# Expert rows summed into the output inside the loop, and expert weights in runs of 8192 bytes

### What does this kernel compute?

```python
def _hier_moe(h, wg, bg, we, be, w_gate, w_up, w_down):
    pg = softmax(xt @ wg + bg);  gw, gi = lax.top_k(pg, 1)              # top-1 of 4 groups
    le = (xt @ we + be) of the chosen group
    ew, ei = lax.top_k(softmax(le), TOP_K);  ew = ew / sum(ew)          # top-2 of its 8 experts
    eid = gi * EXPERTS_PER_GROUP + ei;  cw = gw * ew
    ...
    hb = jax.nn.silu(xb @ w_gate[e]) * (xb @ w_up[e])                   # 1024 -> 512
    out = hb @ w_down[e]                                                # 512 -> 1024
    y = segment_sum(out[dest] * cw_s[:, None], tok_s)                   # two rows per token
x = x + _hier_moe(_rmsnorm(x, norm2_g), ...)
```

### What does the change do?

Two edits in one. First, the assignment rows go. x2 is stored to the output ahead of the loop; for each expert GpSimd gathers the output rows of its tokens (acc) with the same indices, adds them to the expert's rows and scatters the sum back to the output. The router's weight is multiplied into the hidden rows instead. The experts are taken in turn from the four groups (0, 8, 16, 24, 1, ...), so that four experts in a row share no token, and a gather of acc waits for the scatter of four experts before. The stage behind the loop is dropped, and the last expert's addition is done by VectorE. Second, a partition p holds the neighbouring weight rows p*k to p*k+k-1 instead of rows p, p+128, ...; a half of 1 MB is then one run of 8192 bytes per partition (before: runs of 2048 bytes for gate and up, 4096 for down). To match, the normalised rows and the hidden rows are written with their columns permuted (by_run). GpSimd's loop is unrolled, so it needs no index copies but in the overflow part.

```diff
+        def natural(ap, k):
+            return ap.rearrange("q (p k) -> q p k", k=k)
+
+        def by_run(ap, k):
+            return ap.rearrange("q (k p) -> q p k", k=k)
...
-            def expert_half(e, j):
+            def expert_of(n):
+                return n % NG * EPG + n // NG
+
+            def expert_half(e, j, m):
                 w, k = ((w_gate, 4), (w_up, 4), (w_down, 2))[j // 2]
-                src = expert_rows(w, e - 1 if j >= 4 else e)
+                src = expert_rows(w, e)
                 h = j % 2
-                m = place(e, j)
                 sp_.dma_start(raw[m].rearrange("p (k n) -> p k n", k=k),
-                              src[h * k * P:(h + 1) * k * P, :].rearrange("(k p) n -> p k n", p=P)
-                              ).then_inc(e_w[m], 16)
+                              src.rearrange("(p k) n -> p k n", p=P)[:, h * k:(h + 1) * k, :]).then_inc(e_w[m], 16)
...
+                sp_.wait_ge(x2_ready, 2 * t + 2)
+                sp_.dma_start(out_d[t * P:(t + 1) * P, :], x2[:, t, :]).then_inc(x2_stored, 16)
                 sp_.wait_ge(xn_ready, t + 1)
                 sp_.dma_start(xn_d[t * P:(t + 1) * P, :], xn[t % 2]).then_inc(xn_stored[t % 2], 16)
...
-            for t in range(NT):
-                if t >= 2:
-                    sp_.wait_ge(back_in[t - 2], 16 * TOPK)
-                for k in range(TOPK):
-                    r0 = k * T + t * P
-                    sp_.dma_start(back[TOPK * t + k], y_d[r0:r0 + P, :]).then_inc(back_in[t], 16)
...
+            def gather_acc(e):
+                if e >= NG:
+                    pool.wait_ge(y_stored[e % 2], 16 * ((e - NG) // 2 + 1))
+                gather(out_d, idx[:, e:e + 1], acc[e % 2], acc_in[e % 2])
...
+            for e in range(2, NE + 1):
+                pool.wait_ge(e_xps, 2 * e - 2)
+                gather_x(e)
+                d = e - 4
+                if d >= 0:
+                    pool.wait_ge(acc_in[d % 2], 16 * (d // 2 + 1))
+                    pool.wait_ge(e_y, d + 1)
+                    nc.gpsimd.tensor_tensor(yo[d % 2], yo[d % 2], acc[d % 2], ALU.add).then_inc(y_added, 1)
+                    pool.wait_ge(y_added, d + 1)
+                    scatter(idx[:, d:d + 1], d % 2, y_stored[d % 2])
+                    gather_acc(d + 2)
...
-            with pool.Fori(2, NE // 2) as i:
-                for b in range(2):
-                    e = 2 * i + b
-                    pool.wait_ge(e_xps, 2 * e - 2)
-                    gather(e, 4 * i + (2 * b - 7), b, e_x[b])
-                    pool.wait_ge(e_y, e - 3)
-                    scatter(2 * i + (b - 4), 4 * i + (2 * b - 6), b, y_stored[b])
...
-                nc.scalar.mul(xn[t % 2], x2[:, t, :], rs[:, t:t + 1]).then_inc(xn_scaled, 1)
+                nc.scalar.mul(by_run(xn[t % 2], KD), natural(x2[:, t, :], KD), rs[:, t:t + 1]).then_inc(xn_scaled, 1)
...
-                V.tensor_tensor(hb, sg, bank[1][:, :], ALU.mult).then_inc(e_hb, 1)
+                w_col = wslot[:, e - 1:e] if isinstance(e, int) else wslot[:, bass.ds(e - 1, 1)]
+                V.scalar_tensor_tensor(by_run(hb, KF), natural(sg, KF), w_col, natural(bank[1][:, :], KF), ALU.mult,
+                                       ALU.mult).then_inc(e_hb, 1)
...
+            def rows_added():
+                V.tensor_tensor(yo[1][:, 0:BANK], bank[5][:, :], acc[1][:, 0:BANK], ALU.add)
+                return V.tensor_tensor(yo[1][:, BANK:], bank[6][:, :], acc[1][:, BANK:], ALU.add)
...
-            for t in range(NT):
-                dve.wait_ge(back_in[t], 16 * TOPK)
-                for k in range(TOPK):
-                    last = V.scalar_tensor_tensor(x2[:, t, :], back[TOPK * t + k], wts[:, k, t:t + 1], x2[:, t, :],
-                                                  ALU.mult, ALU.add)
```

More of the change, by code:

```diff
@@ L97, in build @@
         xn_d = nc.dram_tensor("xn_scratch", [T, D], F32)[:, :]
-        y_d = nc.dram_tensor("assignment_rows", [TOPK * T, D], F32)[:, :]
         def next_place():
@@ L155, in build @@
         desc_i = sb("desc_i", [P, NE], I32)
+        turns_i = sb("turns_i", [P, NE], I32)
+        turns = sb("turns", [P, NE])
         desc = sb("desc", [P, NE])
         jrow = sb("jrow", [P, NOVF])
-        asg = sb("asg", [P, NBLK], I32)
-        asgc = sb("asgc", [P, 2, 1], I32)
-        asgf = sb("asgf", [P, TOPK, NT])
+        asgf = sb("asgf", [P, NT])
+        wslot = sb("wslot", [P, NBLK])
         wts = sb("wts", [P, TOPK, NT])
@@ L163, in build @@
         idx = sb("idx", [P, NBLK], I32)
-        idxc = sb("idxc", [P, 2, 1], I32)
+        idxc = sb("idxc", [P, 1], I32)
         tokid = sb("tokid", [P, NT], I32)
@@ L227, in build @@
         slot_hots = uc[:, :, :].rearrange("p a b -> p (a b)").rearrange("p (n s) -> p n s", s=P)
-        blk_hots = zAV[:, :, :].rearrange("p t c -> p (t c)")[:, 0:TOPK * NT * NBLK].rearrange(
-            "p (n b) -> p n b", b=NBLK)
+        blk_hots = hT[:, 6:8, :].rearrange("p k t -> p (k t)")[:, 0:TOPK * NT * 2 * NBLK].rearrange(
+            "p (n c b) -> p n c b", c=2, b=NBLK)
         count = sqs[:, 0:P]
         g2b = zAV[:, :, :].rearrange("p t c -> p (t c)")[:, 0:D]
-        back = [ring[:, n // 4, (n % 4) * D:(n % 4 + 1) * D] for n in range(16)]
+        acc = [late[:, b * D:(b + 1) * D] for b in range(2)]
+        g2p = uc[:, 1, :]
         bank = [ctx.enter_context(nc.psum_tensor(f"bank{i}", [P, BANK], F32)) for i in range(8)]
@@ L320, in build @@
         xn_ready = sem("xn_ready")
+        g2_ready = sem("g2_ready")
         xn_stored = [sem(f"xn_stored{b}") for b in range(2)]
@@ L342, in build @@
         (xn_scaled, e_xps, e_col, e_xh, e_xT, e_hi, e_lo, e_used, e_sg, e_hb, e_hps, e_hh, e_hT, e_y,
-         turn, o_w, o_x, o_xps, o_xT, o_gu, o_hT, o_down, o_y, o_stored, out_ready,
-         out_stored) = (sem(n) for n in (
+         turn, o_w, o_x, o_xps, o_xT, o_gu, o_hT, o_down, o_y, o_stored, o_acc,
+         y_added) = (sem(n) for n in (
              "xn_scaled", "e_xps", "e_col", "e_xh", "e_xT", "e_hi", "e_lo", "e_used", "e_sg", "e_hb",
              "e_hps", "e_hh", "e_hT", "e_y", "turn", "o_w", "o_x", "o_xps", "o_xT", "o_gu",
-             "o_hT", "o_down", "o_y", "o_stored", "out_ready", "out_stored"))
-        back_in = [sem(f"back_in{t}") for t in range(NT)]
+             "o_hT", "o_down", "o_y", "o_stored", "o_acc", "y_added"))
+        x2_stored = sem("x2_stored")
+        acc_in = [sem(f"acc_in{b}") for b in range(2)]
         block = ctx.enter_context(nc.Block())
@@ L426, in _ @@
             sp_.dma_start(wa2[:, :], a["gla_wa2"][0]).then_inc(c_late, 16)
-            sp_.dma_start(rw[:, :, 0:NG], rows(a["moe_wg"][0], 0, NG)).then_inc(c_late, 16)
-            sp_.dma_start(rw[:, :, NG:NR], rows(a["moe_we"][0], 0, NE)).then_inc(c_late, 16)
+            for w, c0, c1 in ((a["moe_wg"][0], 0, NG), (a["moe_we"][0], NG, NR)):
+                sp_.dma_start(rw[:, :, c0:c1], w.rearrange("(p k) n -> p k n", p=P)).then_inc(c_late, 16)
             sp_.wait_ge(wbd_zero, 1)
@@ L445, in expert_rows @@
                 return w[e] if isinstance(e, int) else w[bass.ds(e, 1)].rearrange("o r c -> (o r) c")
-            def expert_half(e, j):
+            def expert_of(n):
+                return n % NG * EPG + n // NG
+            def expert_half(e, j, m):
                 w, k = ((w_gate, 4), (w_up, 4), (w_down, 2))[j // 2]
-                src = expert_rows(w, e - 1 if j >= 4 else e)
+                src = expert_rows(w, e)
                 h = j % 2
-                m = place(e, j)
                 sp_.dma_start(raw[m].rearrange("p (k n) -> p k n", k=k),
-                              src[h * k * P:(h + 1) * k * P, :].rearrange("(k p) n -> p k n", p=P)
-                              ).then_inc(e_w[m], 16)
+                              src.rearrange("(p k) n -> p k n", p=P)[:, h * k:(h + 1) * k, :]).then_inc(e_w[m], 16)
             def expert_unit(m, e, s_):
-                k = KF if m == 2 else KD
-                sp_.dma_start(slots[m].rearrange("p (k n) -> p k n", k=k),
-                              expert_rows((w_gate, w_up, w_down)[m], e).rearrange("(k p) n -> p k n", p=P)
+                sp_.dma_start(slots[m], expert_rows((w_gate, w_up, w_down)[m], e).rearrange("(p k) n -> p (k n)", p=P)
                               ).then_inc(s_, 16)
@@ L474, in _ @@
                     for j in range(4):
-                        expert_half(0, j)
+                        expert_half(expert_of(0), j, j)
+                sp_.wait_ge(x2_ready, 2 * t + 2)
+                sp_.dma_start(out_d[t * P:(t + 1) * P, :], x2[:, t, :]).then_inc(x2_stored, 16)
                 sp_.wait_ge(xn_ready, t + 1)
@@ L478, in _ @@
             for j in range(4, 6):
-                expert_half(1, j)
+                expert_half(expert_of(0), j, j)
             for j in range(4):
                 sp_.wait_ge(e_used, nth(0, j))
-                expert_half(1, j)
-            with sp_.Fori(1, NE // 2) as i:
-                for b in range(2):
```

(134 more changed lines are left out.)

### What does the profiler show before the change?

How to read it: one execution, slowest core, us unless ns; L and a number is a source line. 1 busy time by engine, 2 the same in 40 slices (tenths; PEclk the granted TensorE clock), 3 DMA queues, 4 the chain that set the end, 5 groups by cost and what they waited for, 6 DMA issues and landing times.

```text
span 1138.2 us, 13545 instructions
## 1 busy us (share of the span) xinstructions
PE 1027.1 (90%) x4696; PEld 760.1 (67%) x4696; DVE 812.5 (71%) x899; ACT 617.5 (54%) x752; POOL 284.7 (25%) x257
## 2 busy tenths in 40 slices
PE   5999999999997999549999999999999999999940
PEld 3444755555555888537888888878778788787830
DVE  3243738568777554666898988988888888988936
ACT  3021733343543322306778787787877787777820
POOL 4000004224320322121322232334334343333100
PEclk8999999999998999659999999999999999999985
DMA  6702020000004001607999999999999999999938
GB/s 222 237 1 74 1 74 0 1 1 1 1 1 166 37 38 50 247 25 267 363 383 377 375 382 391 385 376 369 385 365 365 389 363 376 382 365 376 369 114 354
DMA packets 118992, 257.52 MB, mean 226 GB/s; under 512 B 19432, under 2 KB 21496, under 8 KB 118960
## 3 DMA queue, kind: packets, MB, share of 16 engines
q1 hardware_dynamic: 107408, 235.88, 56.8%
q0 software_dynamic: 9360, 17.03, 4.0%
q10 hardware_dynamic: 2192, 4.20, 1.0%
HBM read 248.97 MB, written 25.17 MB: 241 GB/s over the span
## 4 chain that ended last, share of the span: by engine, by line
PE 67%; DMA 17%; DVE 10%; ACT 4%; issue 1%; POOL 0%; SPq 0%; POOLq 0%; DVEq 0%; ACTq 0%
PE bank L1775 22%; DMA ring<-in_moe_w_gate_dram 12%; PE bank L1533 10%; PE bank L1785 9%; PE bank L1740 8%; PE bank L1525 7%; DVE w_lo L1280 3%; DMA ring<-assignment_rows 3%; ACT w_hi L887 3%; PE bank L1765 2%; DVE uc L1072 1%; PE bank L1719 1%; DMA g<-in_norm_g_dram 1%; DMA ring<-in_moe_w_up_dram 1%; DVE hT L993 1%
## 5 line engine op out<-in xcount | busy, mean ns | idle before, releaser
L1280 DVE TENSOR_TENSOR w_lo<-ring,w_hi 128x2048 fp32r<-128x2048 f32 x192 | 438.6, 2290 | 68.9 <-ACT w_hi L887 68.1
L887 ACT CAST w_hi<-ring 128x2048 fp32r<-128x2048 f32 x192 | 367.2, 1914 | 117.5 <-DMA ring<-in_moe_w_up_dram 55.2
L1775 PE MATMUL bank<-w_hi,x_hi 128*128 128x512 f32 x512 | 212.0, 414 | 8.0 <-DVE w_lo L1280 6.3
L1775 PE MATMUL bank<-w_hi,x_lo 128*128 128x512 f32 x512 | 202.2, 395 | 0.0
L1775 PE MATMUL bank<-w_lo,x_hi 128*128 128x512 f32 x512 | 201.2, 393 | 0.0
L1533 PE MATMUL bank<-ring,hT 128*128 128x512 f32 (+1 forms) x384 | 142.8, 529 | 1.0 <-ACT zAV L714 1.0
L1775 PEld LDWEIGHTS bank<-w_hi,x_hi 128*128 128x128 f32 x512 | 96.9, 189 | 32.6 <-DVE w_lo L1280 11.5
L1533 PEld LDWEIGHTS bank<-ring,hT 128*128 128x128 f32 x384 | 71.7, 190 | 63.2 <-issue 55.8
L1775 PEld LDWEIGHTS bank<-w_hi,x_lo 128*128 128x128 f32 x512 | 96.8, 189 | 22.0
L1775 PEld LDWEIGHTS bank<-w_lo,x_hi 128*128 128x128 f32 x512 | 97.3, 190 | 17.4
L1525 PE MATMUL bank<-hT,ring 128*128 128x512 f32 x192 | 85.0, 605 | 2.5 <-DVE hT L993 2.5
(11 more groups left out here) (306 smaller groups left out, 1388.3 us busy)
## 6 DMA issues: line engine op xcount, KB each, us to landing
ring<-in_moe_w_gate_dram SPq DMA_DIRECT2D x64, 1024.0 KB, 10.0
ring<-in_moe_w_up_dram SPq DMA_DIRECT2D x64, 1024.0 KB, 10.0
ring<-in_moe_w_down_dram SPq DMA_DIRECT2D x64, 1024.0 KB, 9.9
late<-in_x_dram SPq DMA_DIRECT2D x16, 512.0 KB, 7.4
ring<-assignment_rows SPq DMA_DIRECT2D x16, 512.0 KB, 6.0
ring<-in_w_in_dram SPq DMA_DIRECT2D x3, 2048.0 KB, 12.6
ring<-in_w_out_dram SPq DMA_DIRECT2D x2, 2048.0 KB, 8.3
xn_scratch<-zG SPq DMA_DIRECT2D x8, 512.0 KB, 2.7
```

Source lines behind the costliest of these rows:

```text
L887: nc.scalar.copy(w_hi[m][:, :], raw[m]).then_inc(e_hi, 1)
L1280: V.tensor_tensor(w_lo[m][:, :], raw[m], w_hi[m][:, :].bitcast(F32), ALU.subtract).then_inc(e_lo, 1)
L1775: last = M(bank[bk][:, :], l[b][:, xk], w[j][:, wk], start=(kk == 0 and n == 0), stop=(kk == KD - 1 and n == 2))
```

### What were the times without the change?

| | before |
|---|---|
| median of 3 runs | 1142.93 us |
| lowest and highest | 1140.14 and 1144.25 us |
| span of the profiled execution | 1138.2 us |
| own time of the profiled execution | not recorded beside its span |
| TensorE (PE) busy | 1027.1 us, 90% |
| VectorE (DVE) busy | 812.5 us, 71% |
| ScalarE (ACT) busy | 617.5 us, 54% |
| GpSimd (POOL) busy | 284.7 us, 25% |
| moved by DMA | 257.52 MB, mean 226 GB/s |
| chain that ended last | PE 67%, DMA 17%, DVE 10%, ACT 4% |

### What happened to the run time?

Change in run time: -0.47%.

| | before | after |
|---|---|---|
| median of 20 runs each | 1140.79 us | 1134.88 us |
| lowest and highest | 1137.11 and 1146.6 us | 1131.22 and 1139.17 us |
| span of the profiled execution | 1138.2 us | 1135.6 us |
| its own time | not recorded | 1137.41 us |

The ratio is 0.9953, with a 95% interval of 0.9938 to 0.9968: faster by about 6 us. Forecast was 1102 us, with a range that began at 1090 and ended at 1124. The time lies outside it. The profiled execution of the kernel after took 2.5 us more than its median, so the two spans differ by 2.6 us only.

What follows compares the result with a forecast made beforehand. The prediction took TensorE in the expert loop, with transfers only just keeping up, and a transfer-bound tail to bound the kernel: 1142.9 - 34 (tail) - 7 (loop) = 1102 us, range 1090 to 1124.

Steps and rivals of the forecast that it cites:

- Transfers only just keep up with TensorE: Expert loop: DMA engines full at 381 and 375 GB/s; nineteen experts take 18.28 us each, against a 17.78 us period.
- 0.27 MB more for each expert: Expert loop: reading back output rows raises an expert's transfers from 6.85 MB to 7.12 MB.
- The period of 17.78 us: Expert loop: chain through one expert repeats every 17.78 us (539.23 to 556.99) while TensorE has no gap.
- the 6%: Expert loop: rate gain to 400 GB/s, needed for TensorE's pace, estimated to come mostly from runs of 8192 bytes.
- shorter by 7 us: Expert loop: nineteen experts get back 0.5 us each, some 9 us, of which 7 were counted.
- a rival at 355 GB/s: Expert loop: row gathers collide with weight loads, 20.1 us per expert, kernel near 1174 us; chance of slower 0.04.
- The predicted gain of some 9 us: Expert loop: nineteen experts get back 0.5 us each if the long runs bring the needed rate.
- If only the rate stays at 375 GB/s: Expert loop: without a higher rate an expert takes 19.0 us, kernel about 1135 us; no chance of its own.
- the tail: Behind TensorE's last matmuls: about 9 us instead of 43 remain, so 34 us removed.
- Nothing there is late: GpSimd in the loop: addition of 2.4 us, with two gathers and a scatter some 8 us of 17.78.

### Why was the prediction wrong?

The main cause of the small gain: the change put 32 gathers of output rows, 8.4 MB, into an expert loop whose 16 DMA engines were already full (a share of 1.03 at 375 GB/s), and this gave back most of what the dropped stage behind the loop had freed. With both halves of the change 31 experts took 574.0 us; without the gathers 556.1 us, and the kernel 1113.9 instead of 1134.9 us; with each gather done twice they took 607.2 us and the kernel 1162.9 us.

- "Transfers only just keep up with TensorE" was right, and so was the count of 0.27 MB more for each expert. (The period of 17.78 us is 17.76 by the two starts given for it, and the 6% that were needed are nearer 7% from 375 to 400 GB/s; neither changes the argument.)
- The step that failed was the next one: that runs of 8192 bytes bring the 6% that are needed for 7.12 MB at TensorE's pace, so that the loop becomes shorter by 7 us. It became longer by 17.6 us. The loop moved 377 GB/s after the change and 375 before. The gain was mis-sized, and the loss of rate that comes with the sums' transfers had been put at nothing, but for a rival at 355 GB/s. With the sums in the loop and the old short runs, the rate was 363 GB/s, 12 below the kernel before; the long runs brought it from there to 377, 3.9%; with every gather done twice it fell to 368. They do make transfers cheaper: a median packet of 8192 bytes took 309 ns where four of 2048 took 336. But down weights, a third of the bytes, had runs of 4096 already. With the runs alone TensorE asked for 384 GB/s, and at 6.85 MB that was enough: TensorE had no gap in 340 us, the 31 experts took 548.1 instead of 556.4 us and the kernel 1132.1 us. The predicted gain of some 9 us thus was there, but only for a loop without the gathers.
- The prediction named the branch that came true. "If only the rate stays at 375 GB/s, an expert takes 19.0 us and the time is about 1135 us": in mid loop it took 18.9 us, and the time was 1134.9. The mechanism was right; that the time was met so closely is in part luck. Reckoned like the 1174 us for 355 GB/s, 19.0 us would give some 1139. The 1135 us stand for 26 us lost in the loop and 34 won in the tail, where 17.6 were lost in the loop and 22.7 won behind it. The branch stood outside the range. No row priced the runs, and an unpriced gain had been set as the likeliest case with the range around it.
- The tail was mis-sized. The prediction had 34 us removed, as 9 us instead of 43 behind the last matmul. It was 15.8 us, and 27.0 removed: behind the landing of the last scatter GpSimd still tested for overflow and then drained for 8.1 us before the program could end. Before, this drain (5.9 us) ran beside the reload of the assignment rows and cost nothing. Ahead of TensorE's last matmul 4.3 us more were lost: 1.5 since TensorE waited 3.2 us instead of 1.7 for VectorE's last low part, and 2.9 since its granted clock was 0.50 from 1110.5 to 1117.3 us, the lower of its two levels, 1.2 GHz. It had done nothing from 1108.0 to 1111.2 us.
- "Nothing there is late" held for GpSimd itself, but its addition took 3.5 us, not 2.4, and 30 of VectorE's 192 subtractions took 3.1 us on average instead of 2.28. Without the additions the kernel took 1138.4 us, no gain: VectorE waited for ScalarE's high parts, and these for loads. It may count next: without the gathers VectorE was busy for 337 of 340 us.

The two halves don't add up. The long weight runs alone brought 9 us (ratio 0.9922), the sums in the loop alone cost 16 us (1.0139); the sum of that is 7 us slower, and both together are 6 us faster (0.9953). In the loop the runs save 8.3 us without the sums (548.1 against 556.4), where TensorE stops them, and 24.8 us with them (598.8 against 574.0 us for 31 experts), where only transfers count.

### What carries over to other kernels?

Where transfers already pace a loop, bytes taken from a stage behind it and put into it have to be priced at the loop's rate, before counting what the old stage gives back: here they cost 17.9 us in the loop (574.0 against 556.1 us), and 27.0 us were won behind it. A share of the DMA engines near 1.0 alone doesn't tell: with the long runs alone it was 0.99 too, and TensorE had no gap. A gain in that rate that no row shows belongs in a range, not in the sum. And whoever is made to act last should be looked at for what its program still has to do behind the last transfer.

### What did the runs show of the hardware?

- Packets of the weight queue had medians of 84, 159 and 309 ns for 2048, 4096 and 8192 bytes: 9 ns and 27.3 bytes per ns, which makes 437 GB/s for 16 engines. By the Trainium skill's page "DMA: Bandwidth & Descriptors", section "Where 436 GB/s comes from", 435 GB/s is the ceiling of the ports into SBUF and about 358 GB/s that of HBM for a core. The first agrees with the medians; the 375 to 384 GB/s of the kernel before and of the one with the long runs alone lie above the second, and here the measurement decides. About 7% of the large packets were over 355 ns, with a mean of about 760 ns. The median of 309 ns would make 424 GB/s for 16 engines; these long packets raise the mean to 340 ns, which makes 385.
- GpSimd's addition and VectorE's subtraction, both of SBUF operands, took turns. VectorE, then GpSimd, in the kernel after:

```profile
808.82 2.29 DVE L1295 TENSOR_TENSOR w_lo<-ring,w_hi 128x2048 fp32r<-128x2048 f32 x1 [0.51 <-ACT w_hi L907]
812.56 2.97 DVE L1295 TENSOR_TENSOR w_lo<-ring,w_hi 128x2048 fp32r<-128x2048 f32 x1 [1.45 <-ACT w_hi L907]
```

```profile
809.90 3.48 POOL L662 TENSOR_TENSOR zA<-zA,late 128x1024 f32<-128x1024 f32 x1 [7.30 <-ACT zA L932]
```

  The addition began at 809.90 under a subtraction that ended at 811.11, and took 1.1 us more than the 2.37 us of the one addition that had no subtraction beside it, in the kernel without gathers; the next subtraction began at 812.56 under it, 0.8 us ahead of its end, and took 0.69 us more. The Trainium skill's page "SBUF — State Buffer", section "SBUF: two separate sides", calls the port pair that the two share an exclusive lock for an operation of VectorE with two SBUF inputs against one of GpSimd. The trace agrees.
- The hidden product of 128x512 on VectorE, with its inputs read in order and its result written in steps of 128 elements (512 bytes), took 1.09 us as a plain product and 1.13 us with the weight in it, against 0.68 and 0.73 us without steps.
- GpSimd's closing drain took 5.4 to 5.9 us in the three kernels with 65 indirect transfers, 8.0 to 8.1 us in the four with 97, and 2.0 us in the one with 129, where every gather was done twice. What sets its length stays open.
